# Unused expert slots get row numbers beyond the tensor, in a two-block transformer kernel

## What was changed

The row numbers in the constants are shifted down by 1,024 for the fetch and 2,048 for the store, and the shift is added back when they are copied out of PSUM. A used slot gets its row; an unused one, whose matmul leaves 0, gets row 1,024 of 512, or row 2,048 of 1,024. The indirect transfers get the largest valid row as a bound, and leave out rows beyond it. The spare rows of `YT` and the operation that chose them are gone.

```diff
--- before.py
+++ after.py
@@ -51,6 +51,8 @@

     return n + 1 if n < MOE else MOE + 2 * (n - MOE + 1)

+
+NOROW = 1024

 MIXED = (0, 1, 2, 4, 5, 6, 7, 3)

@@ -208,7 +210,7 @@
         XTG = at("XTG", [KT, S], ar + 40 * KB)

         XD = nc.dram_tensor("XD", (S, D), F32, kind="Internal").ap()
-        YT = [nc.dram_tensor(f"YT{h}", (1 + 2 * S + 16 * P, S), F32, kind="Internal").ap() for h in range(2)]
+        YT = [nc.dram_tensor(f"YT{h}", (2 * S, S), F32, kind="Internal").ap() for h in range(2)]
         HN = at("HN", [TT, D], ar)
         XTK = at("XTK", [TT, D], ar)
         XSL = at("XSL", [4, D], ar + 16 * KB)
@@ -447,7 +449,8 @@
                     if g:
                         pool.wait_ge(s["f_tx"], 4 * (g - 1) + e + 1)
                     at_row = bass.IndirectOffsetOnAxis(rows_in[:, 4 * g + e:4 * g + e + 1], 0)
-                    nc.gpsimd.indirect_dma_start(XSL[:, e, :], None, XD, at_row).then_inc(s[f"in_row{e}"], 16)
+                    nc.gpsimd.indirect_dma_start(XSL[:, e, :], None, XD, at_row, bounds_check=S - 1,
+                                                 oob_is_err=False).then_inc(s[f"in_row{e}"], 16)

             def give(g):

@@ -455,7 +458,8 @@
                     for e in range(4):
                         pool.wait_ge(s["f_ye"], 8 * g + 4 * h + e // 2 + 4)
                         at_row = bass.IndirectOffsetOnAxis(rows_out[:, 4 * g + e:4 * g + e + 1], 0)
-                        nc.gpsimd.indirect_dma_start(YT[h], at_row, YB[:, h, e, :], None).then_inc(s[f"y_out{h}"], 16)
+                        nc.gpsimd.indirect_dma_start(YT[h], at_row, YB[:, h, e, :], None, bounds_check=2 * S - 1,
+                                                     oob_is_err=False).then_inc(s[f"y_out{h}"], 16)

             for g in range(3):
                 fetch(g)
@@ -1805,7 +1809,7 @@
                     for h in range(2):
                         act.wait_ge(s[f"y_out{h}"], 16 * 16)
                         for q in range(TT):
-                            src = YT[h][1:1 + 2 * S].rearrange("(x t p) d -> t p x d", x=2, p=P)[q]
+                            src = YT[h].rearrange("(x t p) d -> t p x d", x=2, p=P)[q]
                             act.dma_start(YG[h][:, q], src).then_inc((loaded_2nd if h else loaded)[q], 16)

             for x in range(2):
@@ -2635,8 +2639,8 @@
                     link(v.tensor_copy(onesr[:, :], ones))
                     link(v.tensor_copy(tokx[:, :, :, 0], cs("token").rearrange("p (t x) -> p t x", t=TT)[:, :, 0:1]
                                        .to_broadcast([P, TT, 4])))
-                    link(v.memset(rows_in[:, :], 0))
-                    link(v.tensor_copy(rows_out[:, :], cs("base")))
+                    link(v.memset(rows_in[:, :], NOROW))
+                    link(v.memset(rows_out[:, :], 2 * NOROW))
                 if m % 2:
                     raw_lower(m - 1)
                     raw_lower(m)
@@ -2720,7 +2724,8 @@
                                         ALU.is_equal).then_inc(s["f_g"], 1)
                     if e:
                         dve.wait_ge(s["f_count"], e + 1)
-                        v.tensor_copy(rows_in[:, e - 1:e], mb[:, (e - 1) % 2, 2 * e - 2:2 * e - 1]).then_inc(s["f_idx"], 1)
+                        v.tensor_scalar(rows_in[:, e - 1:e], mb[:, (e - 1) % 2, 2 * e - 2:2 * e - 1], float(NOROW), None,
+                                        ALU.add).then_inc(s["f_idx"], 1)

             def place(g):

@@ -2732,15 +2737,13 @@

             def give_rows(g, rows):

-                link(v.scalar_tensor_tensor(out=place_of[:, 0:4], in0=rows, scalar=0.0, in1=cs("base", 4 * g, 4 * g + 4),
-                                            op0=ALU.is_equal, op1=ALU.mult))
-                return v.tensor_tensor(rows_out[:, 4 * g:4 * g + 4], place_of[:, 0:4], rows, ALU.add)
+                return v.tensor_scalar(rows_out[:, 4 * g:4 * g + 4], rows, float(2 * NOROW), None, ALU.add)

             def place_rows(g):

                 dve.wait_ge(s["f_count"], 4 * g + 5)
                 rows = rows_bank(g)[:, 8 * g:8 * g + 8].rearrange("p (e x) -> p e x", x=2)
-                v.tensor_copy(rows_in[:, 4 * g:4 * g + 4], rows[:, :, 0])
+                v.tensor_scalar(rows_in[:, 4 * g:4 * g + 4], rows[:, :, 0], float(NOROW), None, ALU.add)
                 give_rows(g, rows[:, :, 1]).then_inc(s["f_idx"], 4)

             def give_rows_first():
@@ -2988,7 +2991,7 @@
         "id64": i % HD == np.arange(HD)[None], "invcnt": np.broadcast_to(1.0 / np.concatenate(cnt)[None], (P, 64)),
         "rank": np.broadcast_to(np.array([[4, 3, 2, 1]]), (P, 4)), "eps": eps,
         "upto": i <= j, "count": np.broadcast_to(np.arange(P)[None] + 1, (P, P)),
-        "token": np.repeat(i + P * np.arange(TT)[None], 2, axis=1) + np.arange(2 * TT)[None] % 2,
+        "token": np.repeat(i + P * np.arange(TT)[None], 2, axis=1) - np.where(np.arange(2 * TT)[None] % 2, 2 * NOROW, NOROW),
         "base": 1 + 2 * S + i + P * np.arange(16)[None],
     }
     return np.concatenate([tab[n].astype(np.float32) for n, _ in CCOLS], axis=1)
```

## What the kernel has to compute

```python
p_grp = softmax(t @ w_rg + b_rg);  g_val, g_idx = top_k(p_grp, 1)
le = (t @ w_re + b_re).reshape(n, 4, 4);  le_sel = le of group g_idx
e_val, e_idx = top_k(softmax(le_sel), 2);  e_val = e_val / sum(e_val)
weight = g_val * e_val;  eid = g_idx * 4 + e_idx
gate = sum(one_hot(eid, 16) * weight)                  # [512, 16]
act = silu(einsum('nd,edf->nef', t, w_e_gate)) * einsum('nd,edf->nef', t, w_e_up)
out = einsum('nef,efd->nd', act * gate, w_e_down)      # D = 1024, f = 256
return rmsnorm(x + out, norm_f_g)
```

## Baseline

| | before |
|---|---|
| time, median of three runs | 1658.11 us |
| the profiled execution, its span | 1655.9 us |
| TensorE busy | 1530.4 us (92%) |
| VectorE, ScalarE busy | 1093.5 us (66%), 705.5 us (43%) |
| GpSimd busy | 57.3 us (3%) |
| read from HBM, written | 175.46 MB, 12.58 MB |
| indirect queue (software, q0) | 4864 packets, 16.78 MB, 2.8% of 16 engines |

### Profiler output for the unedited kernel

One profiled execution on the slowest core, in us unless ns is written; L12 is line 12 of the kernel. 1 busy time (PEld: TensorE's weight loads), 2 busy tenths in 40 slices (PEclk: granted clock), 3 DMA queues, 4 the chain that ended last, 5 costly groups with the idle time before them and its releaser, 6 DMA issues.

```text
span 1655.9 us, 26753 instructions
## 1 busy us (share of the span) xinstructions
PE 1530.4 (92%) x11012; PEld 1284.9 (78%) x11012; DVE 1093.5 (66%) x1661; ACT 705.5 (43%) x1057; POOL 57.3 (3%) x52
## 2 busy tenths in 40 slices
PE   5999988998999999999999999999999888788892
PEld 4889777876878888888878787787898667788892
DVE  5831776686499637637689997455765445677775
ACT  5422444443344333323454222234344346367773
POOL 0000000000000000000000000000000000232121
PEclk9999999999999999999999999999999999999996
DMA  6220000002412222222312222232243103688995
GB/s 249 102 94 9 2 3 3 2 3 78 170 59 102 81 98 102 102 102 85 119 56 98 102 98 81 102 115 102 77 153 134 70 26 112 212 273 324 333 343 209
DMA packets 37832, 189.74 MB, mean 115 GB/s; under 512 B 4305, under 2 KB 4433, under 8 KB 24401
## 3 DMA queue, kind: packets, MB, share of 16 engines
q1 hardware_dynamic: 30672, 167.08, 28.1%
q0 software_dynamic: 4864, 16.78, 2.8%
q10 hardware_dynamic: 2176, 4.19, 0.8%
HBM read 175.46 MB, written 12.58 MB: 114 GB/s over the span
## 4 chain that ended last, share of the span: by engine, by line
PE 70%; DVE 17%; DMA 4%; ACT 4%; issue 3%; POOL 0%; SPq 0%; POOLq 0%; DVEq 0%; ACTq 0%
PE acc L474 18%; PE acc L476 18%; PE acc L475 18%; DMA raw<-wstream 3%; DVE CA L2439 2%; PE acc L725 2%; PE mb L725 1%; DVE wl L1958 1%; DVE wl L1970 1%; ACT wh L1254 1%; PE acc L1032 1%; PE mb L556 1%; DVE sqa L1887 1%; PE mb L610 1%; ACT wh L1267 1%
## 5 line engine op out<-in xcount | busy, mean ns | idle before, releaser
L474 PE MATMUL acc<-XH,wh 128*128 128x512 f32 x1008 | 396.3, 393 | 2.2 <-DVE wl L1970 1.3
L476 PE MATMUL acc<-XH,wl 128*128 128x512 f32 x1008 | 392.4, 389 | 0.0
L475 PE MATMUL acc<-XL,wh 128*128 128x512 f32 x1008 | 392.2, 389 | 0.0
L1267 ACT ACTIVATE wh<-raw 128x2048 fp32r<-128x2048 f32 x99 | 189.3, 1914 | 242.0 <-DMA raw<-wstream 242.0
L1970 DVE TENSOR_TENSOR wl<-raw,wh 128x2048 fp32r<-128x2048 f32 x99 | 226.1, 2287 | 67.2 <-ACT wh L1267 64.0
L474 PEld LDWEIGHTS acc<-XH,wh 128*128 128x128 f32 x1008 | 189.2, 188 | 44.6 <-issue 3.2
L475 PEld LDWEIGHTS acc<-XL,wh 128*128 128x128 f32 x1008 | 189.2, 188 | 40.8 <-issue 1.9
L476 PEld LDWEIGHTS acc<-XH,wl 128*128 128x128 f32 x1008 | 189.2, 188 | 39.6
L1288 ACT ACTIVATE ev<-acc 128x512 f32<-128x512 f32 x146 | 85.5, 597 | 216.7 <-PE acc L476 187.2
L1958 DVE TENSOR_TENSOR wl<-raw,wh 128x1024 fp32r<-128x1024 f32 x96 | 116.5, 1223 | 39.7 <-ACT wh L1254 39.3
L1254 ACT ACTIVATE wh<-raw 128x1024 fp32r<-128x1024 f32 x96 | 100.7, 1059 | 32.1 <-DMA raw<-wstream 31.7
(11 more groups left out here) (533 smaller groups left out, 2768.2 us busy)
## 6 DMA issues: line engine op xcount, KB each, us to landing
raw<-wstream SPq DMA_DIRECT2D x99, 1024.0 KB, 4.8
raw<-wstream SPq DMA_DIRECT2D x96, 512.0 KB, 6.1
YG<-YT ACTq DMA_DIRECT2D x8, 512.0 KB, 6.0
XT<-xT SPq DMA_DIRECT2D x2, 1024.0 KB, 9.7
XT<-xT SPq DMA_DIRECT2D x1, 2048.0 KB, 7.8
XD<-HN SPq DMA_DIRECT2D x4, 512.0 KB, 2.6
out<-XTK SPq DMA_DIRECT2D x4, 512.0 KB, 2.6
cst<-consts SPq DMA_DIRECT2D x1, 1230.0 KB, 18.5
```

The source lines that it names most:

```text
L474: mm(out_, a[0], b[0], start=start, stop=False)
L475: mm(out_, a[0], b[1], start=False, stop=False)
L476: return mm(out_, a[1], b[0], start=False, stop=stop)
L1267: actv(wh[:, n % RING].rearrange("p a b c -> p (a b c)"), raw[:, n % RING, :], ACT.Copy).then_inc(hi_done, 1)
```

## Measured

New time over old: 0.9968, so close to no change.

The kernel after takes 1653.36 us, the median of nine runs (1650.97 to 1656.60); the kernel before, run beside it, 1659.46 us, also of nine (1656.06 to 1662.70). The ratio is 0.9968, with a 95% interval of 0.9954 to 0.9982: by the ratio 5.3 us faster, between 3.0 and 7.6 us. The profiled execution after has a span of 1650.9 us, that before 1655.9 us.

A forecast was written before the change was run, and what follows sets the result against it. In the expert stage transfers and TensorE were both taken as near their limit, with weight loads on the path. From 1658 us, 6 us for weights and 2 us at the last store gave 1650 us, range 1641 to 1660 us.

The forecast's parts named there:

- Half of the bytes, 23 us of transfer time: Expert stage: leaving out unused slots removes about half of the indirect queue's 16.78 MB, 23 of 46 us.
- A quarter of that, 6 us, is won in the stage: Expert stage: freed transfer time goes to weight loads; splitting and matmuls stay on the chain, so about 6 us.
- the case that the prediction named as a way to a smaller gain: Expert slots: used rows lie first; if all used the same transfer engines, those stay as full. No size given.
- The last store, half as large, lands 2 us earlier: Kernel's end: issue of the last eight stores stays; half the rows may land about 2 us earlier than 6.84 us.
- The range test could double the indirect instruction: Last eight stores: doubled instructions cost 7.7 us; with 3 us won elsewhere, 1663 us. Chance of a slower kernel 0.13.
- The rival explanation: Expert stage, posed for the experiments: rows landing sooner alone helps; fetch alone gains 5 to 7 us, stores none. No chance given.

The follow-up runs named there:

- a second profile with all rows moved: The kernel before with range tests added to both indirect transfers, all row numbers in range so that no row is left out; ratio 1.0003 (0.9983 to 1.0023).

## Looking back

### Why the prediction was right, and which step of it failed

The main cause of the 5.3 us (a ratio of 0.9968): in the expert stage the indirect transfers and the stream of weights share the transfer engines, and leaving out the unused rows halves what the indirect transfers move, from 16.78 to 8.40 MB. The weights come sooner: ScalarE's waits for them fell from 31.7 us (28.1 in a second profile with all rows moved) to 19.3 us, and the stage from the first fetch to the last group's stores from 206.7 us (206.9) to 199.6 us. The dose shows it: with only the fetch leaving out its 4.2 MB the ratio was 0.9976, with only the stores 0.9986, with both 0.9968, and with all fetched rows left out as well (12.6 MB; the experts then compute on what the slots held) 0.9945. The range test with no row left out gave 1.0003.

- *Half of the bytes, 23 us of transfer time.* Right: 8.40 MB, and 22 us by the queue's share before (46 us) and after (24 us).
- *A quarter of that, 6 us, is won in the stage.* Right in mechanism and about right in size: 7.1 us in the profiled pair, 5.3 us (3.0 to 7.6) over all runs. But the quarter was a guess, and that it came out near is luck: its reason was incomplete. It was said that only a part is won because splitting and matmuls stay on the path. The runs showed that the place of the used rows also held the gain back, the case that the prediction named as a way to a smaller gain and did not price. With the used rows on every second slot, and no byte less, the kernel took 0.9926 of the time before, and with used and unused slots mixed over all 128 rows 0.9916, where the change as it is took 0.9968; neither of these two intervals (up to 0.9950 and 0.9946) reaches that of the change (from 0.9954). The packets in the traces agree: in the first 12 us of the fetches more than 10 packets of indirect rows were under way at once in 0.73 of the time before, in 0.22 with the change, and in 0.44 and 0.63 with the mixed slots and every second slot. A third order, mixed but inside the first 64 rows, had 0.21; it took 0.9944 (0.9923 to 0.9964), which reaches the intervals of both sides. At the same mean clock, an estimate from straight lines through 131 executions of all kernels, it is 6.5 us faster than the kernel before, near the 5.6 us of the change and far from the 10.1 and 10.2 us of the mixed slots and of every second slot. The profile does not say which engine moves which row, and through which wait the better orders gain is open: ScalarE's wait for weights was 11.9 us with every second slot, but 18.1 us with the mixed ones. The Trainium skill, "DMA: Bandwidth & Descriptors", section "The descriptor swizzle", states for one 1 MiB transfer to 128 partitions that engines 0 to 7 write partitions 0 to 63, each of them two groups of four neighbours, and engines 8 to 15 the others; by it, slots filled from the front would load the lower half of the engines first. With that agree the 0.22 and 0.21 for used rows in the first half, and the gain of the two orders that spread them; the fetch here is half as large as that transfer.
- *The last store, half as large, lands 2 us earlier.* This step failed. From the first of the last eight stores to the end there were 34.31 us before and 34.38 us after, and the last store landed after 6.64 us instead of 6.84. In the profiles with all rows stored the last landing took 6.84 to 7.15 us, with half of them left out and the used ones in the first half 6.38 to 6.75 us, and with the used ones spread 6.07 and 6.13 us. So half of the data is worth some tenths of a microsecond there; what the rest of the landing consists of is open. The eight stores leave one each 1.27 us, and in the chain of waits the last wait for weights had ended more than 10 us ahead of the first of them. The forecast sum was 8 us; without this term it is 6, and 5.3 were measured.
- *The range test could double the indirect instruction.* It did not: 0.97 us where it was 0.96.

The rival explanation, that an expert's rows land sooner and only that helps, has no good place for the stores. With these alone changed, the stage in the profile was 3.9 us shorter; the interval of the measured ratio (0.9971 to 1.0001) just reaches 1, but at the same clock the gain is estimated, from the same lines, at 3.9 us (± 1.2). With seven copies of 1 MB added to the change the stage was 215.4 us, longer than before, though the rows were left out all the same; fetches behind the copies may have landed later too, so this supports the main cause less cleanly. That the rows' earlier landing adds a part of the fetch's gain is not excluded.

### What to carry to other kernels

Price a saved transfer by the wait that it shortens, stage by stage: here 22 us of transfer time gave 5.3 us, inside a stage where before the change the transfer engines were busy for 0.83 of the time and TensorE for 0.87, and nothing at the end, where the landing of the last store counted. Rows that an indirect transfer skips should not lie in one block: place them so that each part of the transfer keeps the same share, which cost nothing here and more than doubled the gain. A rate shown by two or three amounts (none, half, all) tells bandwidth from latency better than a single run can.

### What the runs showed of the hardware that was not expected

A skipped row keeps its place: 4864 packets on the indirect queue with 16.78, 12.59, 8.40 and 4.21 MB. With the change a packet of 4,096 bytes took 179 ns in the mean, and one of skipped rows, 4 or 8 bytes, about 9 ns.

The granted clock of the stage was not the same in all profiles. With the added copies it was 0.92, and TensorE was busy for 187.9 us; with the fetch emptied it was 0.97, and TensorE was busy for 177.9 us with nearly as many matmuls recorded (1437 and 1433). The clock also differed where nothing differs: between 1300 us and the first fetch it was 1.00 in one profile and 0.97 in another. What decides this was not tried.

When TensorE enters the branch with the experts, it has a gap that no wait of the program explains (start us, us, operation, and in brackets the gap ahead of it). The timeline before:

```profile
1427.75 1.60 PE L480 MATMUL mb<-cst 128*128 128x128 f32 x12 [3.79 <-issue]
```

and after:

```profile
1427.22 1.60 PE L484 MATMUL mb<-cst 128*128 128x128 f32 x12 [1.68 <-issue]
```

It is 3.79 us before, 2.23 with the range test alone and 2.68 with the stores alone, so where all rows are fetched, and 1.3 to 1.9 us in the seven others. In all ten traces the gap ends 1.41 to 1.46 us after the end of a packet of 16 KB on a queue of instructions (q8), which lies in the gap or shortly ahead of it: most likely the engine waits for its next instructions. Before, that packet started 1.25 us after the gap began, with the change 0.71 us ahead of it. That the first fetches, under way at this time, hold the packet up is likely by the order of the kernels, but was not isolated. Nor did the stage follow the gap: with the range test alone the gap was 1.6 us shorter than before, and the stage 206.94 us where it was 206.73.
